# Running the decode tile first, and gating the weight conversions at startup, in a hybrid encoder layer

### What is the reference?

```python
def layer_forward(x, pe, attn_fn, gla_s0, gla_block, conv_s0, w):
    h = rms_norm(x, g_pre_mix)
    qa, ka, va, ra, alr, qb, kb, vb, ga, gb = split_cols(h @ w_in)
    oa, s_gla = gla_branch(qa, ka, va, ra, alr, w_a2, b_a2, g_gla, gla_s0, gla_block)
    ob, k_rows, v_rows = attn_fn(qb, kb, vb, rel_bias)
    mix = (jax.nn.sigmoid(ga) * (oa @ w_br_a) + jax.nn.sigmoid(gb) * (ob @ w_br_b)) @ w_out
    x = x + rms_norm(mix, g_post_mix)
    f, conv_new = conv_ffn(rms_norm(x, g_pre_ffn), conv_s0, w_up, conv_w, conv_b, w_down)
    x = x + rms_norm(f, g_post_ffn)
    gate = jax.nn.sigmoid(rms_norm(x, g_pre_ple) @ w_ple_gate)
    x = x + rms_norm(gate * (pe @ w_ple), g_post_ple)
    return x, k_rows, v_rows, s_gla, conv_new

# prompt: x (8, 8192, 1024), zero GLA and convolution states, band attention over its own keys
# sample: x (8, 32, 1024), the same weights, states and 512 key/value rows from caches
```

### What was edited?

The sample tile is emitted first and the 16 prompt tiles after it; the sample's states and caches are loaded at the start, and the states are set to zero between the sample and the prompt. The conversions get a semaphore for each block instead of one for each of seven groups, are issued in the order in which the ring uses the blocks, and each block's conversion waits for the one three places ahead of it. The staging of the caches moves by 8 KB in the shared buffer.

```diff
-        s_conv = [es.enter_context(nc.semaphore(f"s_conv{i}")) for i in range(7)]
+        s_conv = [es.enter_context(nc.semaphore(f"s_conv{i}")) for i in range(NBLK)]
...
-        for bi, b in enumerate(WB):
+        name2idx = {b["name"]: i for i, b in enumerate(WB)}
+        HB = ["va0", "va1"]
+        B2B = ["pg0", "pg1", "pl"]
+        B1B = [b["name"] for b in WB if b["name"] not in HB + B2B]
+        conv_order = [name2idx[n] for n in HB + B1B + B2B]
+        for pos, bi in enumerate(conv_order):
+            b = WB[bi]
+            b["group"] = bi
+            gate = [("scr", conv_order[pos - 3])] if pos >= 3 else []
             for pc_ in b["pieces"]:
...
                 P.add("pool", (lambda e, dst=dst, wv=wv: e.dma_start(out=dst, in_=wv)),
-                      writes=[("scr", b["group"])], dsem=s_conv[b["group"]], group=True)
+                      reads=gate, writes=[("scr", bi)], dsem=s_conv[bi], group=True, lat=6.0)
...
-        order = list(HB)
+        order = HB + B1B + B2B
+        order += HB
         for ti in range(nt):
             order += B1B
             if ti + 1 < nt:
                 order += HB
             order += B2B
-        order += HB + B1B + B2B
...
+        P.add("sp", (lambda e: e.dma_start(out=xbuf[1][0:TS, 0, :], in_=xs)), writes=[("x", 1, 0)], dsem=s_x[1])
         load_x(0)
+        P.add("sp", (lambda e: e.dma_start(out=S_f[:], in_=sg.rearrange("h c v -> c h v"))), writes=["S_f"], dsem=s_l[0])
+        P.add("act", (lambda e: e.activation(out=S_b[:], in_=S_f[:], func=AF.Copy)), reads=["S_f"], writes=["S_b"])
...
+        ckf, ckf_ids = r1(44, 4 * 512, F32)
+        cvf, cvf_ids = r1(52, 4 * 512, F32)
+        ckb, ckb_ids = r1(60, 4 * 512 // 2, BF16)
...
+        tcs = dict(nb=1, bt=TS, par=1, xb=xbuf[1], xi=1, cur_half=0, prev_half=1,
...
+        for _ in emit_tile(tcs):
+            pass
+        P.add("pool", (lambda e: e.dma_start(out=sso.rearrange("h c v -> c h v"), in_=S_f[:])), reads=["S_f"], writes=[("out", "ss")], dsem=s_o[3])
+        conv_store(cso, "cs", s_c[4:6])
+        P.add("pool", lambda e: e.memset(carry[:], 0.0), reads=[("carryall",)], writes=[("carryall",)] + [("carry", j) for j in range(NFF)])
+        P.add("pool", lambda e: e.memset(S_f[:], 0.0), writes=["S_f"])
+        P.add("pool", lambda e: e.memset(S_b[:], 0.0), writes=["S_b"])
+
         if nt > 1:
             load_x(1)
...
         P.add("pool", (lambda e: e.dma_start(out=spo.rearrange("h c v -> c h v"), in_=S_f[:])), reads=["S_f"], writes=[("out", "sp")], dsem=s_o[0])
...
         conv_store(cpo, "cp", s_c[0:2])
```

More of the change, by code:

```diff
@@ L1093, in load_x @@
                   writes=[("x", xi, b) for b in range(4)], dsem=s_x[xi])
[L1095 to L1098, removed]
         def mk_tc(ti):
@@ L1106, in mk_tc @@
                         y_dst=yp[ti * T:(ti + 1) * T, :].rearrange("(b p) d -> p b d", p=128))
[L1108 to L1127, removed]
         def conv_store(dst, key, sems2):
@@ L1134, in conv_store @@
                 P.add("pool", fn, reads=[("carry", j) for j in range(NFF)], writes=[("out", key, r), ("carryall",)], dsem=sems2[r])
-        conv_store(cpo, "cp", s_c[0:2])
-        P.add("sp", (lambda e: e.dma_start(out=S_f[:], in_=sg.rearrange("h c v -> c h v"))), reads=[("out", "sp")], writes=["S_f"], dsem=s_l[0])
+        P.add("sp", (lambda e: e.dma_start(out=xbuf[1][0:TS, 0, :], in_=xs)), writes=[("x", 1, 0)], dsem=s_x[1])
+        load_x(0)
+        P.add("sp", (lambda e: e.dma_start(out=S_f[:], in_=sg.rearrange("h c v -> c h v"))), writes=["S_f"], dsem=s_l[0])
         P.add("act", (lambda e: e.activation(out=S_b[:], in_=S_f[:], func=AF.Copy)), reads=["S_f"], writes=["S_b"])
@@ L1143, in build @@
             P.add("pool", cld, reads=[("carryall",)], writes=[("carry", j) for j in range(NFF)] + [("carryall",)], dsem=s_c[2 + r])
-        ckf, ckf_ids = r1(36, 4 * 512, F32)
-        cvf, cvf_ids = r1(44, 4 * 512, F32)
-        ckb, ckb_ids = r1(52, 4 * 512 // 2, BF16)
+        ckf, ckf_ids = r1(44, 4 * 512, F32)
+        cvf, cvf_ids = r1(52, 4 * 512, F32)
+        ckb, ckb_ids = r1(60, 4 * 512 // 2, BF16)
         ckf = ckf.rearrange("p (b c) -> p b c", c=512)
@@ L1169, in build @@
                                                         in_=cvf[:, b, :].rearrange("p (h e) -> p h e", e=64))), reads=cvf_ids, writes=[("vb", 4 + b)])
-        tcs = dict(nb=1, bt=TS, par=nt % 2, xb=xbuf[nt % 2], xi=nt % 2, cur_half=0, prev_half=1,
+        tcs = dict(nb=1, bt=TS, par=1, xb=xbuf[1], xi=1, cur_half=0, prev_half=1,
                    vb_cur=[0], vb_prev=[4, 5, 6, 7], has_prev=True, kv_out=(kso, vso),
@@ L1177, in build @@
         conv_store(cso, "cs", s_c[4:6])
+        P.add("pool", lambda e: e.memset(carry[:], 0.0), reads=[("carryall",)], writes=[("carryall",)] + [("carry", j) for j in range(NFF)])
+        P.add("pool", lambda e: e.memset(S_f[:], 0.0), writes=["S_f"])
+        P.add("pool", lambda e: e.memset(S_b[:], 0.0), writes=["S_b"])
+        if nt > 1:
+            load_x(1)
+        gens = {0: emit_tile(mk_tc(0))}
+        next(gens[0])
+        for ti in range(nt):
+            next(gens[ti])
+            if ti + 1 < nt:
+                gens[ti + 1] = emit_tile(mk_tc(ti + 1))
+                next(gens[ti + 1])
+            for _ in gens[ti]:
+                pass
+            if ti + 2 < nt:
+                load_x(ti + 2)
+        P.add("pool", (lambda e: e.dma_start(out=spo.rearrange("h c v -> c h v"), in_=S_f[:])), reads=["S_f"], writes=[("out", "sp")], dsem=s_o[0])
+        conv_store(cpo, "cp", s_c[0:2])
         P.add("sp", None, reads=[("out", "y", 0), ("out", "y", 1), ("out", "k"), ("out", "v"), ("out", "sp"), ("out", "cp", 0), ("out", "cp", 1),
```

### What did one profiled run look like?

One profiled execution on the slowest core, in us unless ns is written; L12 is line 12 of the kernel. 1 busy time (PEld: TensorE's weight loads), 2 busy tenths in 40 slices (PEclk: granted clock), 3 DMA queues, 4 the chain that ended last, 5 costly groups with the idle time before them and its releaser, 6 DMA issues.

```text
span 6903.9 us, 91986 instructions; the slowest of 8 cores (6861.3 to 6903.9 us)
## 1 busy us (share of the span) xinstructions
PE 5412.2 (78%) x29035; PEld 2571.3 (37%) x29546; DVE 2865.1 (41%) x4284; ACT 2407.6 (35%) x4795; POOL 799.0 (12%) x1876
## 2 busy tenths in 40 slices
PE   0069888888879888888988888887988888888853
PEld 0033343434334344434434343433434343434422
DVE  0024435253543435354543534444443535344532
ACT  0032433334243333334343333424343333424321
POOL 1210101010010101011010101001010101001010
PEclk9988989897988989897998989898998989899975
DMA  9973323232332323232332423232332323233356
GB/s 131 111 112 112 136 81 125 98 117 93 122 131 88 145 78 121 109 125 97 118 133 86 147 81 113 108 127 103 112 136 85 133 98 113 100 127 112 118 137 161
DMA packets 222299, 791.29 MB, mean 115 GB/s; under 512 B 74480, under 2 KB 116512, under 8 KB 152192
## 3 DMA queue, kind: packets, MB, share of 16 engines
q1 hardware_dynamic: 131008, 709.50, 30.0%
q0 software_dynamic: 90816, 75.88, 7.3%
HBM read 787.17 MB, written 75.80 MB: 125 GB/s over the span
## 4 chain that ended last, share of the span: by engine, by line
PE 47%; DVE 18%; issue 16%; ACT 8%; DMA 6%; POOL 4%; DVEq 1%; ACTq 0%; POOLq 0%; SPq 0%
PE pd L542 18%; PE pd L555 8%; PE pd L1008 7%; DMA sb_wr<-wscr 4%; DVE sb_R L990 4%; DVE sb_R L987 4%; PE pd L839 3%; ACT sb_R L993 3%; PE pd L837 3%; DVE sb_R L984 2%; POOL sb_stat L474 2%; PE pd L860 2%; DVE sb_R L793 2%; PE pd L1018 2%; DVE sb_R L994 1%
## 5 line engine op out<-in xcount | busy, mean ns | idle before, releaser
L542 PE MATMUL pd<-sb_hnT,sb_wr 128*128 128x512 bf16 (+1 forms) x11184 | 2495.6, 377 | 202.8 <-DMA sb_wr<-wscr 104.1
L542 PEld LDWEIGHTS pd<-sb_hnT,sb_wr 128*128 128x128 bf16 x11424 | 1075.4, 100 | 1532.2 <-issue 419.3
L528 PE MATMUL pd<-sb_ident,sb_hntok 128*128 128x128 bf16 (+1 forms) x1560 | 146.9, 259 | 669.1 <-POOL sb_stat L474 382.7
L472 POOL TENSOR_SCALAR sb_stat<-sb_stat 128x1 f32<-128x1 f32 (+1 forms) x455 | 165.4, 364 | 4124.4 <-DVE sb_stat L924 2910.8
L1008 PE MATMUL pd<-sb_wr,sb_R 128*128 128x512 bf16 (+1 forms) x2032 | 495.6, 404 | 143.4 <-DVE sb_R L994 111.0
L555 PE MATMUL pd<-sb_wr,sb_R 128*128 128x512 bf16 (+1 forms) x2292 | 528.0, 386 | 61.8 <-DVE sb_R L913 29.9
L993 ACT ACTIVATE sb_R<-sb_R 128x512 f32<-128x512 f32 (+1 forms) x374 | 226.7, 606 | 735.2 <-DVE sb_R L990 735.0
L849 ACT ACTIVATE sb_R<-pd 128x512 bf16<-128x512 f32 (+1 forms) x630 | 339.5, 598 | 295.3 <-PE pd L860 155.1
L944 ACT ACTIVATE sb_junk<-pd 128x512 bf16<-128x512 f32 x260 | 154.6, 595 | 801.3 <-PE pd L1018 624.9
L555 PE MATMUL pd<-sb_wr,sb_hnT 128*128 128x512 bf16 (+1 forms) x1553 | 401.9, 411 | 31.2 <-DVE sb_hnT L532 22.8
L528 PEld LDWEIGHTS pd<-sb_ident,sb_hntok 128*128 128x128 bf16 (+1 forms) x1560 | 122.4, 117 | 719.5 <-issue 711.7
(11 more groups left out here) (136 smaller groups left out, 5896.7 us busy)
## 6 DMA issues: line engine op xcount, KB each, us to landing
sb_wr<-wscr SPq DMA_DIRECT2D x544, 1024.0 KB, 5.2
sb_wr<-wscr SPq DMA_DIRECT2D x102, 768.0 KB, 4.1
sb_xbuf<-xp SPq DMA_DIRECT2D x16, 2048.0 KB, 9.0
yp<-sb_xbuf POOLq DMA_DIRECT2D x16, 2048.0 KB, 7.7
wscr<-w_up POOLq DMA_DIRECT2D x44, 256.0 KB, 23.1
wscr<-w_in POOLq DMA_DIRECT2D x9, 1024.0 KB, 66.9
sb_wr<-wscr SPq DMA_DIRECT2D x17, 512.0 KB, 5.2
sb_pbuf<-pp SPq DMA_DIRECT2D x16, 512.0 KB, 3.8
```

What stands on the lines that cost most here:

```text
L528: ins = e.transpose(out=pv[:, kc, 0:bt], in_=hb_[0:bt, kc * 128:(kc + 1) * 128], identity=ident[0:bt, 0:bt])
L542: ins = e.matmul(ps[:, 0:TT], lhsT=slot_ap[:, off + kc * kst + col0: off + kc * kst + col0 + 128], rhs=rhs_fn(kc), start=(kc == 0), stop=( ...
```

### How long did it take before?

| | before |
|---|---|
| median of 3 runs | 7083.21 us (7074.62 to 7464.88) |
| profiled execution | 6905.48 us |
| its span, slowest of 8 cores | 6903.9 us (6861.3 to 6903.9) |
| PE busy | 5412.2 us (78%) |
| DVE, ACT, POOL busy | 41%, 35%, 12% |
| PE share of the chain that ended last | 47% |

### What happened to the run time?

The edit saved 0.51% of the run time.

The changed kernel took 7079.13 us (median of 21 runs, 6852.44 to 7476.81) beside 7083.21 us; the ratio to the kernel before is 0.9949, with a 95% interval of 0.9928 to 0.9971. The medians contain executions in which a die ran at a lower clock, the ratio leaves them out. The profiled execution took 6863.94 us, its slowest core 6862.4 us.

A forecast was written before the change was run, and what follows sets the result against it. It took the kernel, where the change acts, as bound by weight conversion and GpSimd's in-order queue; 400 + 204 + 10 + 6218 + 45 = 6877 us, 27 us under the 6904 us span, gave 7055 us on the measured median, range 6960 to 7150.

The forecast's parts named there:

- sixteen prompt tiles stay 6218 us: Middle of the kernel, tile 0's start to the last prompt tile's output projection: unchanged at 6218 us (383 to 6601).
- The conversions: Start of the kernel: with gated weight conversions the sample's weight work begins at about 400 us, between 368 and 462.
- The gate: Three conversion blocks in flight at the start: no loss of rate expected; otherwise the start grows about 130 us, giving 7190 us.
- The sample: The sample tile's weight work, moved from the end to between conversions and prompt tile 0: 204 us, as before.
- The handover, 10 us: Between the sample's weight work and prompt tile 0: some 10 us added.
- The tail, 45 us: Behind the last prompt tile: output store, then two convolution-state stores one after the other, some 45 us added.
- state traffic: Ahead of the sample's weight work at the old kernel's end: 85 us removed, as caches and states load during conversions.

### Why was the prediction right in its total and wrong in its reason?

The predicted 7055 us stands for a ratio of 0.996; 0.9949 (0.9928 to 0.9971) was measured. The direction and the size were right, but the main cause was not among the terms, and the terms that were off cancelled by luck.

**The main cause** is that emitting the sample first shifts a counter that deals out PSUM banks, by 10 modulo 12, for all prompt tiles. With that counter alone set to 10 in the old kernel, prompt first and conversions ungated, the ratio was 0.9899 (0.9855 to 0.9942), and prompt tiles 1 to 15 (from the end of tile 0's down projection to that of the last tile's, medians of the eight cores) took 5791 us instead of 5848 us; the changed kernel takes 5787 us there. With the counter set back in the changed kernel they took 5843 us, and the ratio was 1.0011 (0.998 to 1.0042). So the rearrangement by itself brought nothing that can be measured.

**How the counter costs time.** Each up-projection pair keeps the bank of its value half until the convolution and the gelu of its gate half are done. The next step, the down projection, writes banks 0 to 3. In the old kernel the last value half of every tile sits in one of these (0 or 3 by turns, 1 in the last tile), and TensorE stands idle 7.0 us until VectorE has read it; after the shift it sits in bank 4 in every other tile (5 in the last), and there TensorE waits only for the pair before, 3.2 us. Over tiles 1 to 15 that is 104 us before and 74 us after. With only this last pair's value half put in bank 4 or 5 in the old kernel, the idle time fell to 24 us and all of TensorE's idle time in these tiles by 84 us, and the tiles took 5763 us, 85 us less (70 us on the four cores at the old clock). The Trainium skill, "Perfetto Trace Analysis", Identifying Performance Opportunities, says that a gap which repeats on the engine that should be saturated can mean that PSUM ran out for the next tile. The trace agrees as to the gap (7.0 us in each tile of the old kernel); here there were banks enough, and the wrong one was held. About half of the 57 us that the counter alone gave remains outside this gap: other waits of TensorE fell by 18 us on balance, whether by other banks or by the other order that the host's scheduler then chose, and this was not isolated.

**The step that failed: "sixteen prompt tiles stay 6218 us."** From tile 0's start to the last down projection the slowest core took 6152 us (628.2 to 6780.4). Unchanged code was taken for an unchanged schedule, while the program that emits it keeps state from tile to tile. Of these 66 us, 41 lie in tiles 1 to 15; the other 25 lie in tile 0, which was long on the old kernel's slowest core (361 us to the end of its down projection, median of the cores 343).

**The conversions: right.** The sample's weight work was put at 400 us; it began at 395.5 us, and as forecast the sample's first statistics slipped in among the gated conversions (at 392 us, the last conversion left at 417 us). The gate did not slow it. Without the gate it began at 437 instead of 393 us (medians of cores), since GpSimd's first small load then landed late, behind queued conversions, and GpSimd sat idle for it for 69 us, instead of 3.35 us (core 3). That the gate would help in this way was not seen.

**The sample: too small.** 204 us had been read at the end of the old kernel; at the start it took 225 us (395.5 to 620.4), 21 us more. Most of that lies ahead of its down projection (151 against 133 us, medians of the eight cores): the first weight loads ran beside the last conversions, and two of them took 14.08 and 18.31 us where the old kernel's took 8.80 and 7.57 us. Without the gate the sample began only when the conversions were through, and this stretch took 132 us. From the down projection on, the sample took 75 us against 65 us. There the stores of its convolution state fall among its weight loads, as they did in the old kernel, and while they run, the DMA engines move 95 GB/s at a share of 0.90 instead of 275 GB/s at 0.80. Taking GpSimd's wait for these stores away let tile 0 begin 8 us sooner, but left the end of its down projection nearly where it was (961 against 964 us); the sample's down projection then waited for its weights. The Trainium skill, "DMA: Bandwidth & Descriptors", Queues, rings and completion order, says that each DMA engine takes turns between its queues packet by packet. The trace agrees in that a weight load beside the state stores, there taken from a copy of the state, took 33.77 us, against a median of 5.2 us over the old kernel.

**The handover, 10 us: right.** 620.4 to 628.2 us, 8 us.

**The tail, 45 us: too small.** 82 us on the slowest core. The sum was begun at the last down projection, as if the tile ended there, and left out the per-layer embedding stage that follows. In the old kernel this stage lay within the 85 us that were read as state traffic (its output store was issued at 6682 us, when the sample's weight work was about to begin), so these 85 us could not all go. GpSimd holds that stage up: the first state store lands 22.4 us after its issue, and the second one, which waits for it, stands ahead of the stage's statistics; with the wait taken away the tail fell from 77 to 58 us (medians of four cores).

Put together, the rearrangement takes 222 us from the end and adds 237 us at the start (medians of eight cores); by the prediction's terms it would have been 258 and 231 us. The terms that were off (sample and tail, 58 us too low together; prompt tiles, 66 us too high; the start and the handover, 7 us too high) cancelled to 15 us.

### What carries over to other kernels?

When a change moves work in a program that emits its own schedule, look for state that the moved part leaves behind: a counter, a buffer rotation, a scheduler's clock. Cut both traces at the same events, and compare stretches that the diff doesn't touch before crediting those that it does. Where a rotation of PSUM banks meets a stage with fixed banks, name the banks of the last allocations, so that the longest-held one isn't the first that is wanted.

### What did the runs show of the hardware that was not expected?

Two stores of 11 KB, in elements of 4 bytes, took 24.76 and 27.32 us, longer than the median 1 MB weight load of the old kernel (5.2 us), and while such stores ran, the DMA engines moved a third of the bytes (95 against 275 GB/s). And a small DMA issued behind ungated conversions on GpSimd's queue kept GpSimd idle for 69 us; with three blocks in flight it was 3.35 us (core 3 in both), and the sample's weight work began at 393 instead of 437 us: there a shallow queue served better than a full one.
